# Feed-forward up-projection: two more slots by seven products, and the activation mixes put ahead of the first four scaled copies

## The chip, the cores and the metric

The kernel runs on one core of one Trainium2 chip. The metric is the device time of one execution in microseconds (us). TensorE (PE) multiplies matrices, VectorE (DVE), ScalarE (ACT) and GpSimd (POOL) work on tiles in SBUF or, all but POOL here, in the banks of PSUM that TensorE writes; SyncE (SP) issues the loads of weights. Each engine runs its own list of instructions in order and waits on semaphores for the others.

## The reference

A trunk of four layers takes 256 prompt rows and 8 x 8 sample rows, 320 in all, of width 1024. Each layer has a token mixer (RWKV-7, latent attention, gated DeltaNet, RWKV-7 again) and a gated feed-forward with a causal depthwise convolution of width 3. The change is in the feed-forward:

```
def conv_ffn(x, buf, p, l):
    u, buf_new = causal_conv(x @ p['ffn_w_up'][l], buf, p['ffn_conv_w'][l])
    u = u + p['ffn_conv_b'][l]
    return (jax.nn.silu(u[..., :D_FF]) * u[..., D_FF:]) @ p['ffn_w_down'][l], buf_new
...
        f, fb = conv_ffn(rmsnorm(x, nw[2]), ffn_conv[l], p, l)
        x = x + rmsnorm(f, nw[3])
```

`ffn_w_up` is 1024 x 5632 per layer (2816 gate columns, 2816 value columns), everything in float32.

## The kernel before

Activations lie transposed: `H` holds eight tiles of 128 channels x 320 rows (`NT` = 320, `HN` = 160 is half of it). The up weights of a layer come in 22 slots of 8 x 128 x 256 (1 MB), listed in `UP` (L546), value and gate in turn; a slot makes two output tiles of 128 channels. SP loads slots in order into four buffers (`NS` = 4) and reuses a buffer when the products of the slot four places earlier are done, so the slots 0 to 3 of a layer are loaded before its feed-forward begins.

A layer's feed-forward begins in `pe_first_tiles` (L376): the four tiles of slots 0 and 1 are multiplied with tiles of `H` that ScalarE made without the norm's factor, and TensorE takes the sum of squares in between. When ScalarE has `RS[:, 1]`, the factor 1/rms, three things follow on their engines:

- VectorE (`dve_ffn`, L886) scales `H` in place, eight times 128 x 320 (`dve_scale_h`, L397, with `H` and `RS` both in SBUF). Each waits until TensorE has used that tile unscaled, the last one until the first tiles are finished. Then it multiplies the four finished tiles by the factor on their way from PSUM to the convolution windows `XP` (L894, L895, signal `xp_first`). Then it makes the four mixes of `H` that the seven-product scheme needs (`mixes`, L583 to L588, 128 x 640 each, all operands in SBUF). Then the convolution (L928, L931), the gate (L906, L914, L916), and the sums that put together the seven products (L938 to L969) follow, slot by slot.
- GpSimd (`pool_ffn`, L864) waits for the factor and then makes four sums of quarters of each weight slot that goes by the scheme (`half_sums`, L569 to L574, 128 x 512 each, all operands in SBUF), as its load lands, at most four slots ahead (`NSUM`).
- TensorE multiplies slots that are not in `FASTS` directly, 16 products of 320 columns each (`pe_ffn`, L697), and those in `FASTS` by the scheme of Strassen and Winograd (`pe_fast_up`, L601): 28 products of 160 columns, seven groups of four, in the order m1, m6, m5, m7, m2, m3, m4. m1 needs `H` and the weights alone; m6, m5, m7 and m4 need a mix, m6, m5, m7 and m3 a sum of weights. m2 waits for ScalarE's copy of m1 (`s1c`, L807), m3 for VectorE's `tt` (L954), m4 for `c22` (L938, L939).

`FASTS` is `range(4, 22)`: slots 2 and 3 go directly. Results go to PSUM banks in a ring of six: `unread` (a result nobody reads), the four first tiles, the norm's sum, and again from the start. `bank` lets TensorE wait for the signal by which the earlier content was read: for the first tiles that is `xp_first`. ScalarE (`act_ffn`, L744) makes the first tap of the convolution (L771), then `s1c`, the gate's sigmoid (L790 to L794) and the tails (L780, L781) of each slot, in this order.

Of the kernel before, what the change touches and what calls it, by code (L numbers as in the profile page):

```python
# [22 lines left out]
MT = D // P  # L23
# [159 lines left out]
class Signals:  # L183
# [12 lines left out]
    def to(self, name, step, n=1):  # L196
        sem = SEMAPHORE_OF.get(name, name)
        self.count[sem] = self.count.get(sem, 0) + n
        self.found[name, step] = self.count[sem]
        return self.sem(sem), n  # L200

    def at(self, name, step):
        return self.sem(SEMAPHORE_OF.get(name, name)), (self.values[name, step] if self.values else 1)


def build(nc, io, values, layers=DEPTH):
    ctx = ExitStack()
    with ctx:
        sig = Signals(nc, ctx, values)
        to, at = sig.to, sig.at  # L210
# [15 lines left out]
        H = sb("h", [P, MT, NT])  # L226
# [166 lines left out]
        def dve_scale_h(dve, q, last):  # L393
            dve.wait_ge(*at("rstd", q))
            for m in range(MT):
                dve.wait_ge(*at(*(("h_raw_used", (q, m)) if m < 7 else last)))
                dve.tensor_tensor(H[:, m, :], H[:, m, :], RS[:, 1, :], ALU.mult).then_inc(*to("h", (q, m)))  # L397
# [103 lines left out]
        def pe_out(pe, q, keys, k, ready, rhs, c0=0):  # L501

            for c, slot_keys in enumerate(keys, c0):
# [34 lines left out]
        UMIX = arena(FM0, 4, 4, HN)  # L538
        DMIX = [arena(FM0 + 16 * HN + sum(4 * k // 2 * HN for _, k in DOWN_ROWS[:part]), 4, DOWN_ROWS[part][1] // 2, HN)
                for part in range(3)]  # L540
# [3 lines left out]
        S1C, U2, TT, VV = [HALFSUM[:, i, :] for i in (0, 1)], HALFSUM[:, 2, :], HALFSUM[:, 3, :], HALFSUM[:, 4, :]  # L544

        UP = [(c, half) for c in range(11) for half in range(2)]  # L546
        FASTS = range(4, 22)
        summed = [key for l in range(layers) for key in
                  [("up", l, UP[s][1], UP[s][0]) for s in FASTS] + [("down", l, c, part) for c in range(4) for part in range(3)]]
        sum_of = {key: i for i, key in enumerate(summed)}  # L550
# [25 lines left out]
        DVE_MIX, POOL_MIX = ("mix1", "mix2", "mix3", "mix4"), ("pmix1", "pmix2", "pmix3", "pmix4")  # L576

        def mixes(eng, names, dst, b1, b2, key):

            mix1, mix2, mix3, mix4 = names  # L580
            b11, b12, b21, b22 = b1[:, :, 0:HN], b1[:, :, HN:NT], b2[:, :, 0:HN], b2[:, :, HN:NT]
            t1, t2, t3, t4 = dst
            eng.tensor_tensor(t1, b12, b11, ALU.subtract).then_inc(*to(mix1, key))  # L583
            eng.tensor_tensor(t3, b12, b22, ALU.subtract).then_inc(*to(mix3, key))
            eng.wait_ge(*at(mix1, key))
            eng.tensor_tensor(t2, b22, t1, ALU.subtract).then_inc(*to(mix2, key))
            eng.wait_ge(*at(mix2, key))
            eng.tensor_tensor(t4, b21, t2, ALU.subtract).then_inc(*to(mix4, key))  # L588
# [16 lines left out]
        def pe_fast_up(pe, l, c, half):  # L605

            key = ("up", l, half, c)
            weight(pe, key)
            ops = operands(key, H[:, 0:4, :], H[:, 4:8, :], UMIX)
            made = {"m1": ("fa", ("c11", key)), "m6": ("fb", ("c12", key)), "m7": ("fd", ("c21", key))}  # L610
            place = {"m1": ("fa", 0), "m6": ("fb", 0), "m5": ("fb", 1), "m7": ("fd", 0), "m2": ("fa", 0), "m3": ("fb", 2), "m4": ("fd", 0)}
            read_first = {"m2": "s1c", "m3": "tt", "m4": "c22"}
            for step in PRODUCTS:
                if step in made:
                    bank(pe, (made[step][0], key), made[step][1])
                if step in read_first:
                    pe.wait_ge(*at(read_first[step], key))
                name, i = place[step]
                ps = of((name, key))[:, i * HN:i * HN + HN]
                if step in POOL_SUM:  # L620
                    pe.wait_ge(*at(POOL_SUM[step], key))
                if step in UP_MIX and (c, half) == UP[FASTS[0]]:
                    pe.wait_ge(*at(UP_MIX[step], ("up", l)))
                a, b = ops[step]
                for k in range(4):
                    ins = mm(pe, ps, a[:, k, :], b(k), k == 0 and step not in ("m2", "m4"), k == 3)
                ins.then_inc(*to(step, key))
            weight_used[key] = ("m4", key)
# [58 lines left out]
        def xp_ready(l, n):  # L687

            c, half, j, m = order[n]
            if n < 4:  # L690
                return [("xp_first", (l, half, m))]
            if n // 2 not in FASTS:
                return [("xp", (l, half, m))]
# [3 lines left out]
        def pe_ffn(pe, l):  # L697
# [11 lines left out]
            for n, (c, half, j, m) in enumerate(order):  # L709
                if n < 4:  # L710
                    continue
                if n // 2 in FASTS:
                    if j == 0:
# [30 lines left out]
        def act_ffn(act, l):  # L744
# [54 lines left out]
            for s in range(len(UP) + 1):  # L799
                if s >= 1:  # L800
                    first_taps(s - 1)
                if s in FASTS:
                    key = slot_key(l, s)
# [82 lines left out]
        def dve_ffn(dve, l):  # L886
            q = 4 * l + 2
            dve_scale_h(dve, q, ("up_done", (l, 1, 1)))
            dve.memset(XP[:, :, 0:2], 0.0).then_inc(*to("xp_zero", l))
            for n in range(4):  # L890
                c, half, j, m = order[n]
# [2 lines left out]
                dve.tensor_tensor(XP[:, n, 2:258], ps[:, 0:SEQ], RS[:, 1, 0:SEQ], ALU.mult)  # L894
                dve.tensor_tensor(sample_window(n)[:, :, 2:10], sample(ps[:, SEQ:NT]), sample(RS[:, 1, SEQ:NT]), ALU.mult)\  # L895
                   .then_inc(*to("xp_first", (l, half, m)))
            for m in range(MT):
                dve.wait_ge(*at("h", (q, m)))
            mixes(dve, DVE_MIX, [UMIX[:, i] for i in range(4)], H[:, 0:4, :], H[:, 4:8, :], ("up", l))
            dve.wait_ge(*at("xp_zero", l))  # L900

            def gate_product(n):
# [2697 lines left out]
```

## Time and profile before

| what | value |
|---|---|
| median of 3 runs | 2850.45 us (2849.91 to 2854.39) |
| the profiled execution, its time | 2845.86 us |
| its span, first to last instruction | 2844.2 us |
| TensorE busy | 2716.3 us, 96% of the span |
| VectorE busy | 1411.8 us, 50% |
| ScalarE busy | 1020.4 us, 36% |
| GpSimd busy | 900.5 us, 32% |
| mean granted TensorE clock | 0.988 |

The span is that of the profiled execution, and 1.7 us of its time lie outside it. Times in rows of a timeline count from the start of the span; the first column is the start, the second the duration. The trace holds two records for each float32 product of TensorE, and a few are missing. A share of busy time is a mean over the whole program; what a place costs is read from the timelines of that place, where an idle time stands in brackets with what ended it.

### The profile page before, as it was taken

How to read it: one execution, taken by the hardware profiler on the slowest of the kernel's cores; microseconds unless marked ns; L12 is line 12 of the kernel's file. 1: busy time of each engine (PE TensorE's matmuls, PEld its weight loads, DVE VectorE, ACT ScalarE, POOL GpSimd, SP SyncE). 2: the span in 40 equal slices, each digit the busy share in tenths (PEclk: the TensorE clock that was granted, in tenths of full speed). 3: DMA queues.
4: the chain of work that ended last, by engine and by line, in shares of the span. 5: the costliest groups of instructions: out<-in, count | busy, mean ns of one | idle time of the engine just before them, and what ended most of it. 6: DMA issues, size and time to landing. Idle time of an engine off the chain costs nothing.

```text
span 2844.2 us, 60997 instructions
## 1 busy us (share of the span) xinstructions
PE 2716.3 (96%) x23723; PEld 2248.8 (79%) x23723; DVE 1411.8 (50%) x3233; ACT 1020.4 (36%) x3033; POOL 900.5 (32%) x989
## 2 busy tenths in 40 slices
PE   7999999999999999999999889899998999999998
PEld 4779769997766668998766777669995679868997
DVE  7665546622243316633542565426616875546641
ACT  2233235422432225422655344325512133324531
POOL 0000117773213206774100002118671000115773
PEclk9999999999999999999999999999999999999999
DMA  5420124444233223443433003534442330123442
GB/s 157 157 76 6 39 75 148 135 143 111 81 109 91 76 79 119 134 143 119 130 106 110 6 6 107 168 110 147 135 140 72 119 118 5 25 71 124 134 145 73
DMA packets 356666, 287.97 MB, mean 101 GB/s; under 512 B 74700, under 2 KB 352764, under 8 KB 355996
## 3 DMA queue, kind: packets, MB, share of 16 engines
q1 hardware_dynamic: 337456, 267.03, 30.5%
q10 hardware_dynamic: 14828, 14.93, 1.6%
q8 instruction: 191, 3.13, 0.5%
q0 software_dynamic: 4096, 2.11, 0.4%
q14 instruction: 95, 0.78, 0.1%
HBM read 263.29 MB, written 20.73 MB: 100 GB/s over the span
## 4 chain that ended last, share of the span: by engine, by line
PE 89%; DVE 5%; issue 3%; ACT 2%; POOL 1%; DMA 0%; ACTq 0%; POOLq 0%; DVEq 0%
PE bank L362 85%; PE bank L3177 1%; PE bank L3200 1%; DVE post_scaled L478 0%; DVE x L481 0%; DVE arena L2849 0%; PE bank L1629 0%; POOL arena L1673 0%; DVE small L1444 0%; ACT squares L432 0%; DVE h L460 0%; DVE h L2008 0%; POOL rstd L421 0%; PE bank L1611 0%; PE bank L2310 0%
## 5 line engine op out<-in xcount | busy, mean ns | idle before, releaser
L362 PE MATMUL bank<-arena 128*128 128x160 f32 (+7 forms) x5898 | 762.9, 292 | 12.2 <-DVE arena L2772 5.1
L362 PE MATMUL bank<-arena,weights 128*128 128x160 f32 (+4 forms) x3376 | 707.5, 368 | 8.6 <-DVE arena L1433 6.6
L362 PEld LDWEIGHTS bank<-arena 128*128 128x128 f32 (+2 forms) x5898 | 662.2, 174 | 37.0 <-issue 14.4
L362 PEld LDWEIGHTS bank<-arena,weights 128*128 128x128 f32 (+2 forms) x3376 | 546.0, 188 | 148.2 <-issue 22.5
L362 PE MATMUL bank<-h,weights 128*128 128x320 f32 (+2 forms) x2576 | 567.9, 373 | 8.4 <-ACT h L447 8.4
L362 PEld LDWEIGHTS bank<-h,weights 128*128 128x128 f32 (+1 forms) x2576 | 431.3, 189 | 127.0 <-issue 17.4
L1673 POOL TENSOR_TENSOR arena<-arena,consts 128x256 f32<-128x256 f32 x30 | 22.9, 763 | 824.0 <-DVE arena L1996 578.3
L362 PE MATMUL bank<-h,arena 64*64 64x64 f32 (+3 forms) x3288 | 217.1, 238 | 2.1 <-DVE h L2008 1.7
L569 POOL TENSOR_TENSOR arena<-weights 128x512 f32<-128x512 f32 (+1 forms) x120 | 148.9, 1241 | 158.0 <-DMA weights<-ffn_w_up 70.0
L362 PEld LDWEIGHTS bank<-h,arena 64*64 64x64 f32 (+1 forms) x3288 | 190.9, 147 | 6.6 <-DVE h L2008 2.8
L771 ACT ACTIVATE bank<-arena,params 128x336 f32<-128x336 f32 x176 | 110.5, 634 | 120.2 <-issue 58.4
L571 POOL TENSOR_TENSOR arena<-arena,weights 128x512 f32<-128x512 f32 (+1 forms) x120 | 149.7, 1247 | 9.4
L572 POOL TENSOR_TENSOR arena<-weights 128x512 f32<-128x512 f32 (+1 forms) x120 | 148.1, 1234 | 0.0
L574 POOL TENSOR_TENSOR arena<-arena,weights 128x512 f32<-128x512 f32 (+1 forms) x120 | 148.0, 1233 | 0.0
L478 DVE SCALAR_TENSOR_TENSOR post_scaled<-h,params,rstd 128x320 f32<-128x320 f32 x64 | 42.2, 659 | 183.1 <-ACT rstd L441 183.1
L978 DVE TENSOR_TENSOR small<-bank,small 128x160 f32<-128x160 f32 x16 | 5.2, 325 | 257.4 <-ACT small L834 257.4
L3494 POOL DMA_DIRECT2D arena<-cache_mla_krope x128 | 68.6, 536 | 181.5 <-issue 181.3
L421 POOL TENSOR_TENSOR rstd<-rstd,squares 128x320 f32<-128x320 f32 x70 | 62.7, 896 | 145.9 <-ACT squares L432 141.4
L928 DVE SCALAR_TENSOR_TENSOR bank<-arena,params,bank 128x336 f32<-128x336 f32 x176 | 99.6, 566 | 15.4 <-ACT bank L771 15.2
L362 PE MATMUL bank<-squares,arena 64*128 64x128 f32 (+2 forms) x736 | 85.0, 293 | 8.0 <-ACT arena L3342 6.9
L362 PE MATMUL bank<-squares,consts 128*128 128x320 f32 (+3 forms) x264 | 77.1, 414 | 12.8 <-ACT squares L432 10.9
L2021 DVE TENSOR_TENSOR arena<-bank,consts 128x256 f32<-128x256 f32 x132 | 55.5, 424 | 66.4 <-PE bank L362 65.4
(370 smaller groups left out, 3637.1 us busy)
## 6 DMA issues: line engine op xcount, KB each, us to landing
weights<-ffn_w_up SPq DMA_DIRECT2D x88, 1024.0 KB, 5.1
weights<-ffn_w_down SPq DMA_DIRECT2D x32, 1024.0 KB, 5.1
weights<-rw_wrkv SPq DMA_DIRECT2D x24, 1024.0 KB, 5.0
weights<-gdn_w_in SPq DMA_DIRECT2D x24, 1024.0 KB, 5.4
arena<-cache_mla_latent SPq DMA_DIRECT2D x108, 128.0 KB, 2.3
weights<-ffn_w_down SPq DMA_DIRECT2D x16, 768.0 KB, 4.4
weights<-rw_wo SPq DMA_DIRECT2D x8, 1024.0 KB, 5.0
weights<-gdn_wo SPq DMA_DIRECT2D x8, 1024.0 KB, 5.5
```

The source lines that it names most:

```text
L362: return pe.matmul(out, lhsT, rhs, start=first, stop=last, skip_group_check=True)
L421: pool.tensor_tensor(RS[:, 0, :], SQ[:, 0, :] if m == 1 else RS[:, 0, :], SQ[:, m % 4, :], ALU.add)\
L478: dve.scalar_tensor_tensor(out=PS[:, m % 2, :], in0=H[:, m, :], scalar=par("norm_w", q * 8 + m), in1=RS[:, 1, :], op0=ALU.mult, op1=ALU.mu ...
L569: eng.tensor_tensor(s1, a21, a22, ALU.add).then_inc(*to(made["m5"], key))
L571: eng.tensor_tensor(s2, s1, a11, ALU.add).then_inc(*to(made["m6"], key))
L572: eng.tensor_tensor(s3, a11, a21, ALU.add).then_inc(*to(made["m7"], key))
L574: eng.tensor_tensor(s4, s2, a12, ALU.add).then_inc(*to(made["m3"], key))
L771: act.activation(tap_bank(l, n), XP[:, n % 4, 2:338], ACT.Identity, scale=par("ffn_conv_w", (l * 3 + 2) * 44 + half * FT + m), bias=par("f ...
L928: dve.scalar_tensor_tensor(out=tap_bank(l, n), in0=XP[:, n % 4, 1:337], scalar=w(1), in1=tap_bank(l, n), op0=ALU.mult, op1=ALU.add).then_i ...
L2021: dve.tensor_tensor(un["p"], of(("p", l, n, lev))[:, 0:256].rearrange("p (a b) -> p a b", a=4), const(f"low{lev}").unsqueeze(1).broadcast_ ...
L3177: ins = pe.transpose(ps[:, j * P:j * P + P], page_rows(b, 4 * g + j)[:, ct * P:ct * P + P], ident)
L3494: pool.dma_start(PGR[:, b % 2, j * ROPE:(j + 1) * ROPE], io["cache_mla_krope"][0][bass.ds(page, 1), :, :] .rearrange("a p c -> (a p) c")). ...
```

## The change

`FASTS` begins at 2: slots 2 and 3 of each layer go by the seven products too, in all eight slots. Slot 2 is then the first of the scheme, so its m1 is made to wait for the scaled `H` tile 3 and its m6 for tile 7. In `dve_ffn` the four mixes stand before the copies of the first four tiles and not behind them.

```
-        FASTS = range(4, 22)
+        FASTS = range(2, 22)
...
                 if step in read_first:
                     pe.wait_ge(*at(read_first[step], key))
+                if step in ("m1", "m6") and (c, half) == UP[FASTS[0]]:
+                    pe.wait_ge(*at("h", (4 * l + 2, 3 if step == "m1" else 7)))
                 name, i = place[step]
...
         def dve_ffn(dve, l):
             q = 4 * l + 2
             dve_scale_h(dve, q, ("up_done", (l, 1, 1)))
+            for m in range(MT):
+                dve.wait_ge(*at("h", (q, m)))
+            mixes(dve, DVE_MIX, [UMIX[:, i] for i in range(4)], H[:, 0:4, :], H[:, 4:8, :], ("up", l))
             dve.memset(XP[:, :, 0:2], 0.0).then_inc(*to("xp_zero", l))
             for n in range(4):
...
                    .then_inc(*to("xp_first", (l, half, m)))
-            for m in range(MT):
-                dve.wait_ge(*at("h", (q, m)))
-            mixes(dve, DVE_MIX, [UMIX[:, i] for i in range(4)], H[:, 0:4, :], H[:, 4:8, :], ("up", l))
             dve.wait_ge(*at("xp_zero", l))
```

The two places that the change moves, in layer 0 (the other layers have the same). First TensorE behind the first tiles, with the PSUM bank and the signals that a product waits for; `fast_weights` are GpSimd's sums, `fast_activations` the mixes, `fast_copies` is `s1c`, `fast_tiles` stands for VectorE's results. Before:

```order
L362 MATMUL bank0<-h,weights 128x320
L362 MATMUL bank4<-h,weights 128x320 [waits h,slot0]
L362 MATMUL bank4<-h,weights 128x320 [waits h] x7
L362 MATMUL bank5<-h,weights 128x320 [waits xp_first,slot0]
L362 MATMUL bank5<-h,weights 128x320 x7
L362 MATMUL bank6<-h,weights 128x320 [waits xp_first,slot1]
L362 MATMUL bank6<-h,weights 128x320 x7
L362 MATMUL bank7<-h,weights 128x320 [waits xp_first,slot1]
L362 MATMUL bank7<-h,weights 128x320 x7
L362 MATMUL bank0<-h,weights 128x160 [waits xp_first,slot2]
L362 MATMUL bank0<-h,weights 128x160 x3
L362 MATMUL bank1<-arena 128x160 [waits fast_activations,fast_weights,norm_rstd]
```

And with the change:

```order
L362 MATMUL bank0<-h,weights 128x320
L362 MATMUL bank4<-h,weights 128x160 [waits h,slot0]
L362 MATMUL bank4<-h,weights 128x160 x3
L362 MATMUL bank5<-arena 128x160 [waits fast_weights,fast_activations,h,xp_first]
L362 MATMUL bank5<-arena 128x160 x3
L362 MATMUL bank5<-arena 128x160 [waits fast_activations,fast_weights]
L362 MATMUL bank6<-arena 128x160 [waits fast_activations,fast_weights,xp_first]
L362 MATMUL bank4<-h,weights 128x160 [waits fast_copies]
L362 MATMUL bank5<-h,arena 128x160 [waits fast_weights,fast_tiles]
L362 MATMUL bank6<-arena,weights 128x160 [waits fast_activations,fast_tiles]
```

The first product on bank 5, which holds the first of the first tiles, stood eight products of 320 columns behind them; it now stands four products of 160 columns behind them and waits for four signals, `xp_first` among them.

Second VectorE from the scaling of `H` on. Before:

```order
L397 TENSOR_TENSOR h<-h,rstd 128x320 [waits h_raw_used,norm_rstd]
L397 TENSOR_TENSOR h<-h,rstd 128x320 [waits h_raw_used] x6
L397 TENSOR_TENSOR h<-h,rstd 128x320 [waits products]
L889 MEMSET arena 128x4x2
L894 TENSOR_TENSOR arena<-bank,rstd 128x256 [waits products]
L895 TENSOR_TENSOR arena<-bank,rstd 128x8x8
L583 TENSOR_TENSOR arena<-h 128x640 [waits h]
L584 TENSOR_TENSOR arena<-h 128x640
L586 TENSOR_TENSOR arena<-h,arena 128x640 [waits fast_activations]
L588 TENSOR_TENSOR arena<-h,arena 128x640 [waits fast_activations]
```

(L894 and L895 stand four times.) With the change:

```order
L397 TENSOR_TENSOR h<-h,rstd 128x320 [waits products]
L583 TENSOR_TENSOR arena<-h 128x640 [waits h]
L584 TENSOR_TENSOR arena<-h 128x640
L586 TENSOR_TENSOR arena<-h,arena 128x640 [waits fast_activations]
L588 TENSOR_TENSOR arena<-h,arena 128x640 [waits fast_activations]
L894 MEMSET arena 128x4x2
L899 TENSOR_TENSOR arena<-bank,rstd 128x256 [waits products]
L900 TENSOR_TENSOR arena<-bank,rstd 128x8x8
```

The mixes are now between the scaling and the copies. On GpSimd the list begins two slots, that is eight sums, earlier: its first sum still waits for the norm's factor, and for the load of slot 2 in place of slot 4.

## Rows read from the trace of the kernel before

**Rows 1.** The page: busy time of engines, and the chain that ended last.

```profile
PE 2716.3 (96%) x23723; PEld 2248.8 (79%) x23723; DVE 1411.8 (50%) x3233; ACT 1020.4 (36%) x3033; POOL 900.5 (32%) x989
...
PE 89%; DVE 5%; issue 3%; ACT 2%; POOL 1%; DMA 0%; ACTq 0%; POOLq 0%; DVEq 0%
```

**Rows 2.** Timeline of PE, layer 0, first tiles to the second seven-product slot.

```profile
424.00 24.94 PE L362 MATMUL bank<-h,weights 128*128 128x320 f32 x96
448.77 3.42 PE L362 MATMUL bank<-arena 128*128 128x160 f32 x24
...
456.38 3.42 PE L362 MATMUL bank<-arena 128*128 128x160 f32 x24
```

**Rows 3.** Stretches: length, busy PE, PEld, DVE, ACT, POOL, then PEclk, DMA share, GB/s.

```profile
414.00:425.20 11.20, 11.20 (x43) 7.92 (x42) 7.72 (x9) 5.85 (x14) 5.22 (x6) 1.00 0.00 1
425.20:430.50 5.30, 5.30 (x22) 3.72 (x21) 3.00 (x7) 0.51 (x5) 0.00 (x0) 1.00 0.00 0
...
430.50:560.00 129.50, 129.50 (x892) 124.43 (x891) 84.47 (x241) 68.68 (x234) 99.29 (x85) 1.00 0.45 147
```

**Rows 4.** Timeline of DVE, layer 0, from the scaling to the first convolution.

```profile
425.26 2.50 DVE L397 TENSOR_TENSOR h<-h,rstd 128x320 f32<-128x320 f32 x6 [3.40 <-ACT rstd L441]
428.50 0.49 DVE L397 TENSOR_TENSOR h<-h,rstd 128x320 f32<-128x320 f32 x1 [0.74 <-PE bank L362]
430.66 0.49 DVE L397 TENSOR_TENSOR h<-h,rstd 128x320 f32<-128x320 f32 x1 [1.66 <-PE bank L362]
431.08 0.41 DVE L894 TENSOR_TENSOR arena<-bank,rstd 128x256 f32<-128x256 f32 x1
...
431.41 0.21 DVE L895 TENSOR_TENSOR arena<-bank,rstd 128x64 f32<-128x64 f32 x1
...
432.93 0.82 DVE L583 TENSOR_TENSOR arena<-h 128x640 f32<-128x640 f32 x1
...
435.25 1.77 DVE L588 TENSOR_TENSOR arena<-h,arena 128x640 f32<-128x640 f32 x1
436.94 0.56 DVE L928 SCALAR_TENSOR_TENSOR bank<-arena,params,bank 128x336 f32<-128x336 f32 x1
```

**Rows 5.** Timeline of POOL, layer 0, the first weight sums.

```profile
434.84 1.50 POOL L569 TENSOR_TENSOR arena<-weights 128x512 f32<-128x512 f32 x1 [13.34 <-DMA weights<-ffn_w_up]
436.42 1.73 POOL L571 TENSOR_TENSOR arena<-arena,weights 128x512 f32<-128x512 f32 x1
438.11 1.27 POOL L572 TENSOR_TENSOR arena<-weights 128x512 f32<-128x512 f32 x1
```

**Rows 6.** Timelines of DVE and POOL, two SBUF inputs of 320 columns against GpSimd.

```profile
419.54 1.15 DVE L478 SCALAR_TENSOR_TENSOR post_scaled<-h,params,rstd 128x320 f32<-128x320 f32 x1
...
419.41 0.93 POOL L421 TENSOR_TENSOR rstd<-rstd,squares 128x320 f32<-128x320 f32 x1
```

**Rows 7.** Timelines of DVE and POOL, layer 2's mixer, two instructions back to back.

```profile
1757.59 1.13 DVE L2828 TENSOR_TENSOR arena<-arena 128x512 f32<-128x512 f32 x1 [1.50 <-PE bank L362]
1758.63 0.72 DVE L2828 TENSOR_TENSOR arena<-arena 128x512 f32<-128x512 f32 x1
1756.27 1.90 POOL L2892 TENSOR_TENSOR arena<-arena,consts 128x1024 f32<-128x1024 f32 x1
1758.11 0.70 POOL L2876 COPY arena<-arena 128x64 f32<-128x64 f32 x1
```

**Rows 8.** Timelines of ACT and DVE, layer 0, first taps and slot 4's sums.

```profile
439.36 1.18 ACT L771 ACTIVATE bank<-arena,params 128x336 f32<-128x336 f32 x2
...
449.71 0.29 ACT L807 ACTIVATE small<-bank 128x160 f32<-128x160 f32 x1
...
442.18 0.92 DVE L906 TENSOR_TENSOR bank<-arena,bank 128x336 f32<-128x336 f32 x2
...
451.43 0.32 DVE L952 TENSOR_TENSOR small<-bank,small 128x160 f32<-128x160 f32 x1
451.79 0.32 DVE L954 TENSOR_TENSOR small<-bank,small 128x160 f32<-128x160 f32 x1
...
453.02 0.21 DVE L939 TENSOR_TENSOR arena<-bank,small 128x64 f32<-128x64 f32 x1
```

**Rows 9.** Stretches around the long idle time of PE in layer 3's mixer.

```profile
2168.00:2173.40 5.40, 0.04 (x1) 0.02 (x1) 4.22 (x11) 1.00 (x2) 0.00 (x0) 0.78 0.00 0
...
2177.10:2181.40 4.30, 4.30 (x17) 2.94 (x19) 4.30 (x10) 0.00 (x0) 0.00 (x0) 0.51 0.00 0
```

More of the change, by code:

```diff
@@ L546, in build @@
         UP = [(c, half) for c in range(11) for half in range(2)]
-        FASTS = range(4, 22)
+        FASTS = range(2, 22)
         summed = [key for l in range(layers) for key in
@@ L617, in pe_fast_up @@
                     pe.wait_ge(*at(read_first[step], key))
+                if step in ("m1", "m6") and (c, half) == UP[FASTS[0]]:
+                    pe.wait_ge(*at("h", (4 * l + 2, 3 if step == "m1" else 7)))
                 name, i = place[step]
@@ L888, in dve_ffn @@
             dve_scale_h(dve, q, ("up_done", (l, 1, 1)))
+            for m in range(MT):
+                dve.wait_ge(*at("h", (q, m)))
+            mixes(dve, DVE_MIX, [UMIX[:, i] for i in range(4)], H[:, 0:4, :], H[:, 4:8, :], ("up", l))
             dve.memset(XP[:, :, 0:2], 0.0).then_inc(*to("xp_zero", l))
@@ L896, in dve_ffn @@
                    .then_inc(*to("xp_first", (l, half, m)))
-            for m in range(MT):
-                dve.wait_ge(*at("h", (q, m)))
-            mixes(dve, DVE_MIX, [UMIX[:, i] for i in range(4)], H[:, 0:4, :], H[:, 4:8, :], ("up", l))
             dve.wait_ge(*at("xp_zero", l))
```

## The prediction

> **What bounds the kernel now.** The page's busy times come first: TensorE works 96% of the span, and the chain of waits that ended last lies on it for 89% [rows 1]. What TensorE does less is therefore gained, and any wait put before it is paid, unless work elsewhere gives it back. In the feed-forward of layer 0 the stretches show TensorE busy for all of 129.50 us behind the first tiles, at the full granted clock (1.00, the 2.4 GHz level) [rows 3]; the four layers have the same picture, so I work out layer 0 and multiply by four.
>
> TensorE's timeline gives the size of a slot. The first group of m6, m5, m7 of slot 4 starts at 448.77, that of slot 5 at 456.38 [rows 2]: a slot by seven products takes 7.61 us, one of its seven steps 1.09, and slot 4 begins with its m1 at 448.77 - 1.09 = 447.68. From 424.00 to there lie 12 products of the first tiles and the 32 of slots 2 and 3, 44 in 23.68 us, 0.538 each. So the first tiles end at 430.46 and a direct slot takes 16 x 0.538 = 8.61.
>
> **What the change takes away.** Two slots at 8.61 - 7.61 = 1.00 us are 2.00 per layer, 8.0 us in all, 0.28% of the profiled 2845.86. That is the whole possible gain; 0.2% (5.7 us) is about what a measurement of this kernel can tell from no change. Any idle time of over 2.00 us per layer that TensorE gets turns it into a loss.
>
> **What it moves, first: GpSimd.** Before, GpSimd's first weight sum waited 13.34 us for slot 4's load, until 434.84 [rows 5]. Now the first sums are those of slots 2 and 3. Their loads are there: in the stretches from 414.00 to 430.50 the DMA moves nothing more, since the four buffers are full [rows 3]. So GpSimd begins as soon as it sees the factor, at about 425.3, the moment at which VectorE begins to scale `H` [rows 4]. It has eight sums to do in slots 2 and 3 and, from 434.84 on, four in slot 4, 1.27 us each when undisturbed [rows 5].
>
> **What two such engines do to each other.** Scaling and mixes read two operands from SBUF, and so do GpSimd's sums. The last mix, L588, took 1.77 us where L583, of the same shape, took 0.82 [rows 4]: GpSimd's L569 ran until 434.84 + 1.50 = 436.34, and L588 ended at 437.02, 0.68 later. GpSimd's next sum, L571, took 1.73 in place of 1.27: it ended at 438.15, so it worked from 436.88 on, 0.14 before L588's recorded end [rows 4, 5]. With 320 columns the same: L478 ended at 420.69, 0.35 behind the GpSimd instruction that ended at 420.34 [rows 6]. The two work in turns, one whole instruction each. They do so when VectorE's instructions stand back to back too: the first L2828 ended at 1758.72, 0.55 behind GpSimd's L2892 (1758.17); the GpSimd copy that was waiting ended at 1758.81, and the second L2828, which began at 1758.63, only at 1759.35 [rows 7]. So VectorE does not keep its turn through a run of instructions. One turn of each costs 1.27 + 0.35 - 0.14 = 1.48 us with a scaling and 1.27 + 0.68 - 0.14 = 1.81 with a mix, as long as GpSimd has sums to do.
>
> The Trainium skill's page "SBUF — State Buffer", section "Who interferes with whom", says that a VectorE instruction with two SBUF inputs and a GpSimd instruction that reads SBUF exclude each other, and that whoever comes first keeps the port for its whole instruction. The rows agree but for the last point, the 0.14 us; by the page's wording twelve turns would be 12 x 0.14 = 1.7 us longer per layer, and the sum below 2910 in place of 2903.
>
> **What it moves, second: VectorE.** The first scaling ends at 425.26 + 0.49 = 425.75; seven more turns of 1.48 bring the eighth to 436.1. (Tile 3 is scaled at 430.2, in time for m1 at 430.46.) Before, the eighth ended at 431.15, right behind the first tiles [rows 4]. Then four mixes at 1.81, beside GpSimd's eighth sum to its eleventh, end at 436.1 + 7.25 = 443.35. Only then come the copies of the first tiles. They read PSUM and are not disturbed: the first is done 0.54 after its start [rows 4], at 443.8.
>
> **TensorE's waits.** m6 of slot 2 needs its mix, and it needs bank 5, which the first of the first tiles holds until it is copied. The bank comes last. m1 ends at 430.46 + 1.09 = 431.55, m6 starts at 443.85: **12.3 us** idle.
>
> The rest of slot 2 follows VectorE. Four copies take 1.85 (431.08 to 432.93 [rows 4]), so the convolution starts at 445.1, 8.2 later than its 436.94 before [rows 4]. ScalarE's first taps of the second pair, 439.36 + 1.18 = 440.54 before [rows 8], end at 448.75, and `s1c` behind them at 449.0 (0.29 [rows 8]). m6, m5, m7 are done at 443.85 + 3.26 = 447.1, so m2 waits until 449.05: **1.95 us**. VectorE is through the second pair's convolution at 442.18 + 8.2 = 450.4 [rows 8] and needs 0.7 for `tt` (451.43 to 452.11 for slot 4 [rows 8]): m3 starts at 451.1 in place of 450.15, **0.95 us**. From L952 to `c22` it takes 453.23 - 451.43 = 1.8 [rows 8], so `c22` is there at 452.2, when m3 ends. m4 ends at 453.3.
>
> Slot 3 finds its banks, mixes and sums ready and takes 7.61: slot 4 begins at 460.9 in place of 447.68. That is 15.2 - 2.0 = **13.2 us** more per layer, **53 us** for four. Later slots run as before, behind a VectorE and a GpSimd that are no later relative to TensorE than they were. Loads of slots 6 and 7 come later by as much as TensorE, which hides them as before. Nothing gives the time back, since TensorE had no idle time there [rows 3].
>
> **The clock.** 12 us of idleness are new here. The nearest rows: after 5.40 us with TensorE almost idle, work went on from 2177.10 at a granted clock of 0.51, the 1.2 GHz level, for 4.30 us [rows 9]. Beginning at m6, such a stretch makes m6, m5, m7 end at about 449.3 and not 447.1, and m2 waits for `s1c` until 449.05 anyway. Cost: 0.2 us per layer if it lasts as there, taken as nothing; were it to last through m4, slot 2 would end some 2.5 us later, 10 us in all.
>
> **Sum.** 2845.86 + 53 = 2898.9 for an execution like the profiled one; that one lies 4.6 below the median of the runs, so the median becomes 2850.45 + 53 = **2903 us**. With the clock's upper bound, and the page's turns, it is 2910 to 2920.
>
> **The rivals.**
> - *VectorE keeps its turn through a run.* Then six scalings stay as they were, until 427.8; GpSimd gets in only where VectorE waits, at the last two scalings, and ahead of the first and the last mix. That puts the copies at 437.0 in place of 443.3, 6.2 earlier, and all that hangs on them: +7.0 per layer, 2878. Against it: rows 7. 10%.
> - *No collision*, for instance because GpSimd comes late. Mixes then end 3.04 behind 431.08 (three steps as L583 to L588 began, 2.32, and a last one of 0.72), the copies start at 434.1, 9.1 earlier: +4.1 per layer, 2867. Even so it is slower, by the bank and the convolution. Against it: the DMA's rest in rows 3. 5%.
> - *Faster.* The seven products of slot 2 find everything in time, and the 2.0 us per layer are kept: 2842. It decides at the copies: the first must be done by 431.55 for the whole gain, and what TensorE idles in slot 2 must be under 2.00 in all. For it: the mixes move ahead, and m6 could use its mix at 433.4 without a collision. Against it: even then the bank is free at 434.7 and the convolution is late. 2%.
> - *Between these*, with the second slot waiting too, or the clock low for longer: 2910 to 2925. 8%.
>
> That the change does not do what it says is excluded by the order of the instructions.
>
> **How the numbers follow.** My forecast has 75%. The range takes it with the clock's bound, and the first rival: 2875 to 2920; outside are no collision, faster, and part of the last. All cases but one are slower by over 0.2%: slower 0.96, same 0.02, faster 0.02.
>
> **What would show it.** In the changed kernel's timeline of layer 0: scalings of about 1.5 us each between GpSimd sums of about 1.7; mixes of 1.8 to 2; TensorE idle for about 12 us ahead of the second group of slot 2, ended by VectorE's first copy; two short waits, for ScalarE's copy and for VectorE, in the same slot; none in slot 3. It would be wrong if scalings run at 0.49 while GpSimd works, if the wait ahead of m6 is ended by a mix or a weight sum, or if TensorE makes up time behind slot 4.

## The result, and the profile after

| what | before | after |
|---|---|---|
| median of 5 runs each | 2849.91 us (2845.29 to 2854.39) | 2897.97 us (2897.29 to 2902.63) |
| the profiled execution | 2845.86 us | 2901.97 us |
| its span | 2844.2 us | 2900.3 us |
| mean granted TensorE clock | 0.988 | 0.979 |

The changed kernel takes 1.018 times as long (95% interval 1.0168 to 1.0191): slower, by 48 us between the medians. The two profiled executions lie 56.1 us apart. Of these, 2.8 arise before the first feed-forward: VectorE's scaling of `H` begins at 428.07 in layer 0, at 425.26 before [rows 4]. Times below are therefore counted from that start of the scaling, layer by layer.

The page of the changed kernel: busy times, the chain that ended last, and the costliest group of TensorE, which now has idle time before it.

```profile
PE 2723.3 (94%) x23915; PEld 2273.9 (78%) x23915; DVE 1466.2 (51%) x3289; ACT 1020.0 (35%) x3017; POOL 953.3 (33%) x1021
...
PE 86%; DVE 7%; issue 3%; ACT 2%; POOL 1%; DMA 0%; ACTq 0%; POOLq 0%; DVEq 0%
...
L362 PE MATMUL bank<-arena 128*128 128x160 f32 (+8 forms) x6090 | 802.3, 295 | 60.2 <-DVE arena L900 48.3
```

VectorE's share of the chain went from 5% to 7% [rows 1], its busy time rose by 54 us though it does little more work, and 48.3 us of TensorE's idle time end with one line of VectorE, L900: four times 12.1, once per layer. TensorE's busy time did not fall by the 8 us of the saved products but rose by 7.

The timeline of TensorE in the changed kernel, layer 0, from the last first tiles to m6 of slot 4 (start, duration, operation, in brackets the idle time before it and what ended it):

```profile
426.81 7.71 PE L362 MATMUL bank<-h,weights 128*128 128x320 f32 x32
446.60 6.28 PE L362 MATMUL bank<-arena 128*128 128x160 f32 x24 [12.09 <-DVE arena L900]
452.72 1.25 PE L362 MATMUL bank<-h,weights 128*128 128x160 f32 x8
453.83 1.35 PE L362 MATMUL bank<-h,arena 128*128 128x160 f32 x8
...
457.23 3.42 PE L362 MATMUL bank<-arena 128*128 128x160 f32 x24
...
464.83 3.42 PE L362 MATMUL bank<-arena 128*128 128x160 f32 x24
```

m6, m5, m7 of slot 2 start after 12.09 us of nothing and take 6.28 where those of slots 3 and 4 take 3.42. From 457.23 on a slot takes 7.60 and nothing waits. m6 of slot 4 starts 464.83 - 428.07 = 36.76 behind the scaling; before it was 448.77 - 425.26 = 23.51 [rows 2, 4]. That is **+13.25 us**, the same to 0.01 in all four layers of this execution, 53.0 in all, and none of it is given back by the end of the feed-forward.

The timelines of VectorE, with ScalarE's `s1c` (here L809) as the last line, and of GpSimd there, in the changed kernel:

```profile
428.07 10.80 DVE L397 TENSOR_TENSOR h<-h,rstd 128x320 f32<-128x320 f32 x8 [3.41 <-ACT rstd L441]
439.00 1.67 DVE L583 TENSOR_TENSOR arena<-h 128x640 f32<-128x640 f32 x1
440.59 1.88 DVE L584 TENSOR_TENSOR arena<-h 128x640 f32<-128x640 f32 x1
442.39 1.88 DVE L586 TENSOR_TENSOR arena<-h,arena 128x640 f32<-128x640 f32 x1
444.30 1.77 DVE L588 TENSOR_TENSOR arena<-h,arena 128x640 f32<-128x640 f32 x1
446.01 0.41 DVE L899 TENSOR_TENSOR arena<-bank,rstd 128x256 f32<-128x256 f32 x1
...
446.34 0.21 DVE L900 TENSOR_TENSOR arena<-bank,rstd 128x64 f32<-128x64 f32 x1
...
447.86 0.56 DVE L930 SCALAR_TENSOR_TENSOR bank<-arena,params,bank 128x336 f32<-128x336 f32 x1
...
453.45 0.32 DVE L956 TENSOR_TENSOR small<-bank,small 128x160 f32<-128x160 f32 x1
...
451.39 0.28 ACT L809 ACTIVATE small<-bank 128x160 f32<-128x160 f32 x1
```

```profile
428.11 1.57 POOL L569 TENSOR_TENSOR arena<-weights 128x512 f32<-128x512 f32 x1 [3.81 <-ACT rstd L441]
429.76 1.39 POOL L571 TENSOR_TENSOR arena<-arena,weights 128x512 f32<-128x512 f32 x1
431.12 1.51 POOL L572 TENSOR_TENSOR arena<-weights 128x512 f32<-128x512 f32 x1
432.60 1.51 POOL L574 TENSOR_TENSOR arena<-arena,weights 128x512 f32<-128x512 f32 x1
434.07 1.51 POOL L569 TENSOR_TENSOR arena<-weights 128x512 f32<-128x512 f32 x1
...
439.95 1.84 POOL L569 TENSOR_TENSOR arena<-weights 128x512 f32<-128x512 f32 x1
...
447.16 1.27 POOL L569 TENSOR_TENSOR arena<-weights 128x512 f32<-128x512 f32 x1
```

GpSimd's first sum starts 0.04 behind the first scaling. From there the two alternate: while VectorE scales, the sums start 1.35 to 1.65 apart, 1.48 in the mean ((439.95 - 428.11) / 8; undisturbed ones start 1.22 to 1.35 apart), mixes take 1.67 to 1.88 where an undisturbed one takes 0.82 [rows 4], and GpSimd is back at 1.27 for a sum as soon as VectorE reads PSUM (447.16). From the first scaling to the first copy, over eight scalings and four mixes, pass 446.01 - 428.07 = 17.9 us.

Stretches of the changed kernel (length, busy PE, PEld, DVE, ACT, POOL, then the granted clock of TensorE as PEclk, DMA share, GB/s):

```profile
430.46:444.00 13.54, 4.05 (x20) 2.92 (x18) 13.41 (x9) 0.00 (x0) 13.38 (x10) 0.80 0.47 155
444.00:448.00 4.00, 1.40 (x5) 1.40 (x6) 3.97 (x12) 1.42 (x5) 4.00 (x3) 0.50 0.00 0
448.00:452.00 4.00, 4.00 (x17) 4.00 (x16) 3.07 (x6) 2.32 (x9) 3.92 (x4) 0.50 0.00 0
452.00:456.00 4.00, 4.00 (x29) 3.88 (x28) 3.93 (x15) 3.18 (x13) 0.22 (x1) 0.97 0.00 0
```

When TensorE starts again at 446.60 it is granted 0.50, the 1.2 GHz level, until about 452; that is the nearly doubled time of m6, m5, m7.

### The profile page after: what moved, and what is told of

The parts are those of the page before. It is cut to its first block, busy times and chain, and to the rows that moved or that the text cites. A ratio compares the mean times of both kernels' runs of the same rounds, so it can differ in the third digit from the quotient of the medians.

```text
span 2900.3 us, 61529 instructions
## 1 busy us (share of the span) xinstructions
PE 2723.3 (94%) x23915; PEld 2273.9 (78%) x23915; DVE 1466.2 (51%) x3289; ACT 1020.0 (35%) x3017; POOL 953.3 (33%) x1021
## 4 chain that ended last, share of the span: by engine, by line
PE 86%; DVE 7%; issue 3%; ACT 2%; POOL 1%; DMA 0%; ACTq 0%; POOLq 0%; DVEq 0%
PE bank L362 82%; DVE h L397 1%; PE bank L3179 1%; PE bank L3202 0%; DVE post_scaled L478 0%; DVE x L481 0%; DVE arena L2851 0%; PE bank L1631 0%; POOL arena L1675 0%; DVE small L1446 0%; ACT squares L432 0%; DVE h L460 0%; ACT rstd L438 0%; DVE arena L586 0%; DVE arena L584 0%
## 5 line engine op out<-in xcount | busy, mean ns | idle before, releaser
L362 PE MATMUL bank<-arena 128*128 128x160 f32 (+8 forms) x6090 | 802.3, 295 | 60.2 <-DVE arena L900 48.3
L362 PEld LDWEIGHTS bank<-arena 128*128 128x128 f32 (+2 forms) x6090 | 700.8, 177 | 85.6 <-DVE arena L900 49.3
L362 PE MATMUL bank<-arena,weights 128*128 128x160 f32 (+4 forms) x3440 | 718.9, 367 | 8.6 <-DVE arena L1435 6.6
L362 PEld LDWEIGHTS bank<-arena,weights 128*128 128x128 f32 (+2 forms) x3440 | 556.4, 189 | 148.4 <-issue 23.9
L362 PE MATMUL bank<-h,weights 128*128 128x160 f32 (+2 forms) x2448 | 519.0, 363 | 8.4 <-ACT h L447 8.4
L362 PEld LDWEIGHTS bank<-h,weights 128*128 128x128 f32 (+1 forms) x2448 | 400.9, 189 | 106.8 <-issue 18.1
L362 PE MATMUL bank<-h,arena 64*64 64x64 f32 (+3 forms) x3352 | 228.0, 239 | 2.6 <-DVE h L2010 1.7
L569 POOL TENSOR_TENSOR arena<-weights 128x512 f32<-128x512 f32 (+1 forms) x128 | 162.6, 1271 | 160.3 <-DMA weights<-ffn_w_up 96.7
L571 POOL TENSOR_TENSOR arena<-arena,weights 128x512 f32<-128x512 f32 (+1 forms) x128 | 160.8, 1256 | 10.0
L574 POOL TENSOR_TENSOR arena<-arena,weights 128x512 f32<-128x512 f32 (+1 forms) x128 | 162.5, 1270 | 0.0
L572 POOL TENSOR_TENSOR arena<-weights 128x512 f32<-128x512 f32 (+1 forms) x128 | 162.5, 1269 | 0.0
L940 DVE TENSOR_TENSOR arena<-bank,small 128x96 f32<-128x96 f32 x160 | 41.0, 256 | 102.0 <-PE bank L362 102.0
```

Source lines behind the costliest of these rows:

```text
L362: return pe.matmul(out, lhsT, rhs, start=first, stop=last, skip_group_check=True)
L569: eng.tensor_tensor(s1, a21, a22, ALU.add).then_inc(*to(made["m5"], key))
L571: eng.tensor_tensor(s2, s1, a11, ALU.add).then_inc(*to(made["m6"], key))
L572: eng.tensor_tensor(s3, a11, a21, ALU.add).then_inc(*to(made["m7"], key))
L574: eng.tensor_tensor(s4, s2, a12, ALU.add).then_inc(*to(made["m3"], key))
L940: dve.tensor_tensor(XP[:, n % 4, 2 + HN:258], ps[:, 0:SEQ - HN], add[:, 0:SEQ - HN], op)
```

## Experiments

What these are to separate: the theory says that GpSimd's earlier sums take turns with VectorE's scalings and mixes (most of the loss), that the PSUM bank and the convolution behind the late copies are the rest, and that clock and order are worth nothing. Rivals: the copies behind the mixes are the cause by themselves, the half clock is, or TensorE is late whenever the scheme starts at the third slot. "The fifth slot" is slot 4. Its m3 starts 4.35 behind its m6, so 27.86 us behind the start of the scaling in the kernel before and 41.11 in the changed one; the lag below is this number. Each version is set beside runs of the kernel before on the same chip (medians 2846.1 for the first four, 2846.7 for the next four, 2846.9 for the last), the changed kernel beside those of the result.

| version | median, us | ratio to before (95%) | lag, us |
|---|---|---|---|
| changed kernel | 2897.97 | 1.018 (1.0168 to 1.0191) | 41.11 |
| 1 sums behind the mixes | 2871.13 | 1.0095 (1.0074 to 1.0116) | 33.17 to 34.54 |
| 2 copies first | 2897.75 | 1.0182 (1.0165 to 1.0199) | 40.48 |
| 3 order alone | 2849.40 | 1.0009 (0.9999 to 1.0018) | 28.23 |
| 4 TensorE kept at work | 2903.34 | 1.0196 (1.0178 to 1.0213) | 41.14 (layer 0: 42.54) |
| 5 third slot's sums early | 2864.97 | 1.0062 (1.0046 to 1.0077) | 32.28 |
| 6 and the chain ahead | 2860.14 | 1.0044 (1.0029 to 1.006) | 31.05 |
| 7 from the fourth slot on | 2851.85 | 1.0016 (1.0007 to 1.0025) | 29.75 (layer 0: 31.42) |
| 8 and the chain ahead | 2845.38 | 0.9997 (0.9988 to 1.0006) | 27.62 |
| 9 and `s1c` earlier | 2839.81 | 0.9976 (0.9966 to 0.9986) | 26.85 |

**1. GpSimd's sums behind the mixes.** One line of the changed kernel: GpSimd waits for the last mix and no longer only for the factor.

```
         def pool_ffn(pool, l):
-            pool.wait_ge(*at("rstd", 4 * l + 2))
+            pool.wait_ge(*at("mix4", ("up", l)))
```

> GpSimd waits for the last mix, and not for the norm's factor, before its first weight sum; all else as in the changed kernel. Collision theory: scalings at 0.49 us, the eighth done 5.9 us behind the start of scaling, mixes at 0.82, copies begin about 9.0 us behind that start (18.0 in the changed kernel). m6 then waits for the second weight sum, some 2.6 us behind the last mix: TensorE idle about 5.3 us in place of 12.1. Slot 4 comes 4.1 us per layer later than in the kernel before (13.25 in the changed one), 5.7 if the clock falls again: 2866 to 2873 us. Rival, the order of mixes and copies and the bank cost the time and the collision only goes along with it: over 2890.

Timelines of TensorE, VectorE and GpSimd in this version, layer 2:

```profile
1934.27 6.25 PE L362 MATMUL bank<-arena 128*128 128x160 f32 x24 [5.71 <-POOL arena L571]
...
1922.11 2.50 DVE L397 TENSOR_TENSOR h<-h,rstd 128x320 f32<-128x320 f32 x6 [3.41 <-ACT rstd L441]
...
1928.14 0.83 DVE L583 TENSOR_TENSOR arena<-h 128x640 f32<-128x640 f32 x1
...
1931.37 1.27 POOL L569 TENSOR_TENSOR arena<-weights 128x512 f32<-128x512 f32 x1 [13.01 <-DVE arena L588]
```

Six scalings are back at 2.50 us, a mix at 0.83, a sum at 1.27, and the loss fell from 48 to 25 us with the same work on every engine. So the collision is the larger half of the loss: 6.6 to 7.9 us of the 13.25 per layer in this version, in which the sums come late. It is not the loads that slow VectorE: while these mixes ran (1928.14 to 1931.29) the DMA moved 350 GB/s, and in the changed kernel it moved nothing during the first slow scalings (428.07 to 430.46). Now the sums are what m6 waits for. The half clock, which the changed kernel hid, showed here: m6, m5, m7 took 4.90 to 6.25 us, the granted clock was 0.50 from 1934.30 to 1938.00 in layer 2, and the lag of the four layers is not one number but four.

**2. Copies first.** The scheme still begins at the third slot, and the mixes go back behind the copies.

```
             dve_scale_h(dve, q, ("up_done", (l, 1, 1)))
-            for m in range(MT):
-                dve.wait_ge(*at("h", (q, m)))
-            mixes(dve, DVE_MIX, [UMIX[:, i] for i in range(4)], H[:, 0:4, :], H[:, 4:8, :], ("up", l))
...
                    .then_inc(*to("xp_first", (l, half, m)))
+            for m in range(MT):
+                dve.wait_ge(*at("h", (q, m)))
+            mixes(dve, DVE_MIX, [UMIX[:, i] for i in range(4)], H[:, 0:4, :], H[:, 4:8, :], ("up", l))
```

> Slots 2 and 3 by seven products as in the changed kernel, but the four copies stand ahead of the mixes again, as in the kernel before. Collision theory: the scalings still take 10.8 us, the copies follow undisturbed, the mixes take turns with GpSimd behind them; m6 waits for its mix in place of the bank, at nearly the same moment, and the convolution begins at the same moment: 2896 to 2901 us, no change that can be measured. Rival, the order costs it: TensorE idle falls by several us per layer, 2860 to 2880.

Timeline of TensorE in this version, layer 0:

```profile
444.10 5.61 PE L362 MATMUL bank<-arena 128*128 128x160 f32 x24 [11.12 <-DVE arena L586]
```

The wait is ended by a mix in place of a copy, about 1 us earlier, and the time is the changed kernel's.

**3. The order alone**: the scheme from the fifth slot on, as in the kernel before, and the mixes ahead of the copies. Set beside the changed kernel:

```
-        FASTS = range(2, 22)
+        FASTS = range(4, 22)
...
-                if step in ("m1", "m6") and (c, half) == UP[FASTS[0]]:
-                    pe.wait_ge(*at("h", (4 * l + 2, 3 if step == "m1" else 7)))
```

> The kernel before with the mixes ahead of the copies, slots 2 and 3 direct. Collision theory: GpSimd has no sum to do until slot 4 has landed, so the four mixes run at 0.82 us each, the convolution begins about 0.9 us earlier than before, and the direct slot 2 finds its second bank free just when it wants it: 2850 us, no change. Rival, the order costs it: the second tile of slot 2 waits 3 us or more for its bank, 2862 us or more.

No change that can be told: the mixes ahead of the copies are neither the cause nor a help. (The lag is 0.37 longer.)

**4. TensorE kept at work in the wait.** Behind m1 of slot 2 TensorE makes 20 products of constants into a bank that is free; they add work and serve nothing else.

```
                 ins.then_inc(*to(step, key))
+                if step == "m1" and (c, half) == UP[FASTS[0]]:
+                    pe.wait_ge(*at("rstd_ln", 4 * l + 2))
+                    spare = of(("norm", 4 * l + 2))
+                    for _ in range(20):
+                        mm(pe, spare[:, 0:NT], ones, C[:, 0:NT], True, True)
```

> The changed kernel with 20 products of 320 columns on constants, into the bank of the norm's sum, between m1 and m6 of slot 2 of each layer: work of no use that fills 10.8 us of TensorE's wait. If VectorE's chain sets the end of slot 2, the granted clock stays at 1.00, m6, m5 and m7 take 3.3 us in place of 6.1, and the two waits that I forecast appear, 1.9 us for ScalarE's copy and 2.0 for VectorE: 2896 to 2900 us, no change. Rival, the low clock is what slot 2 pays: 2.9 us per layer less, 2886 to 2889.

Timeline of TensorE in this version, layer 1, and below it a stretch there:

```profile
1102.61 10.93 PE L362 MATMUL bank<-consts 128*128 128x320 f32 x40
1114.89 3.53 PE L362 MATMUL bank<-arena 128*128 128x160 f32 x24 [1.35 <-DVE arena L905]
1120.01 1.35 PE L362 MATMUL bank<-h,weights 128*128 128x160 f32 x8 [1.59 <-ACT small L814]
1122.11 1.35 PE L362 MATMUL bank<-h,arena 128*128 128x160 f32 x8 [0.75 <-DVE small L961]
```

```profile
1118.50:1123.00 4.50, 2.25 (x14) 2.01 (x15) 3.69 (x10) 4.37 (x14) 2.01 (x2) 1.00 0.00 0
```

At full clock m6, m5, m7 take 3.53 again, and in the place of the lost time stand the two waits forecast, for ScalarE's `s1c` and for VectorE's `tt`, of 1.59 and 0.75 us of idle time where 1.9 and 2.0 were expected. The lag is 41.14 beside 41.11: in the changed kernel the half clock only filled waits that were there anyway. (In layer 0 the clock fell behind the two waits, to 0.74 from 453 to 457, and cost 1.4 us.) The median, 2903.3, lies above the 2896 to 2900 expected; the lags account for 1.4 us of that, and for the rest the traces show no cause inside the feed-forwards.

**5. Only the third slot's sums early.** GpSimd makes them before the factor is there, and the others behind the mixes.

```
         def pool_ffn(pool, l):
-            pool.wait_ge(*at("rstd", 4 * l + 2))
...
             for s in FASTS:
+                if s == FASTS[0] + 1:
+                    pool.wait_ge(*at("mix4", ("up", l)))
                 half_sums(pool, slot_key(l, s), POOL_SUM)
```

> The changed kernel, but GpSimd makes the four sums of slot 2 as soon as its squares are done, without waiting for the norm's factor, and waits for the last mix before the sums of slot 3. Only the first scaling can collide, and the weight sums are ready long before m6, so m6 waits for the first copy alone: TensorE idle 3.2 us (5.7 when the sums came behind the mixes). If the convolution of the first tiles sets the end of slot 2, slot 4 comes 4.1 us per layer later than in the kernel before all the same (5.3 to 6.7 there): some 16 us slower than before, ratio 1.006. If m6's start sets it, 2.5 us per layer better than with the sums behind the mixes: 3 us later per layer, ratio 1.004.

Timeline of TensorE in this version, layer 0, and below it the first line of the same place in layer 1:

```profile
434.72 3.53 PE L362 MATMUL bank<-arena 128*128 128x160 f32 x24 [3.26 <-DVE arena L901]
439.84 1.35 PE L362 MATMUL bank<-h,weights 128*128 128x160 f32 x8 [1.59 <-ACT small L809]
441.94 1.35 PE L362 MATMUL bank<-h,arena 128*128 128x160 f32 x8 [0.75 <-DVE small L957]
```

```profile
1094.33 5.20 PE L362 MATMUL bank<-arena 128*128 128x160 f32 x24 [3.26 <-DVE arena L901]
```

With the collision gone but for one sum beside the first scalings, which delays nothing behind them, and with slot 2's sums in time, each layer still loses 32.28 - 27.86 = 4.42 us. In layer 0 these are 3.26 for the bank that the first copy frees, then 1.59 and 0.75 for the engines behind the late convolution, and some 0.27 at each of the three restarts (from m6 to m2 pass 439.84 - 434.72 = 5.12: the 3.26 that three groups take at full clock, and 1.59 + 0.27), together 6.4, against 2.00 saved. In layers 1 to 3 the granted clock fell (0.63 to 0.66 over the 3.26 us from the start of m6), and the slower groups fill the wait of 1.59; the lag is the same. This is the rival "no collision" of the prediction, with its 4.1. The other 41.11 - 32.28 = 8.83 us of the changed kernel's lag are the collision's.

**6. The chain ahead.** Version 5, and for slots 2 and 3 ScalarE makes `s1c` ahead of the previous slot's taps, VectorE makes `u2`, `tt` and `c22` ahead of its convolution.

```
+            if 2 in AHEAD:
+                s1c(2)
             for s in range(len(UP) + 1):
+                if s in AHEAD and s > 2:
+                    s1c(s)
                 if s >= 1:
                     first_taps(s - 1)
...
             for s in range(1, len(UP) + 1):
-                conv(2 * s - 2)
-                conv(2 * s - 1)
+                if s not in AHEAD:
+                    conv(2 * s - 2)
+                    conv(2 * s - 1)
...
+                if s in AHEAD:
+                    dve.wait_ge(*at("m7", key))
+                    dve.wait_ge(*at("tt", key))
+                    last_half(2 * s + 1, "c22", key, fd, TT, ALU.add)
+                    conv(2 * s - 2)
+                    conv(2 * s - 1)
```

> As the run with early sums, and in slots 2 and 3 ScalarE's copy s1c stands ahead of the first taps of the slot before, and VectorE's u2, tt and c22 ahead of its convolution. If the convolution chain was what held slot 2 behind m6, m2, m3 and m4 no longer wait, slot 2 ends 3.2 us late and slot 3 runs with little waiting: slot 4 comes 1.1 to 2.5 us per layer later than before (4.1 without this), ratio 1.002 to 1.004. If something else held it, no change against the run with early sums.

Timeline of TensorE in this version, layer 0, and below it a stretch there:

```profile
433.66 5.20 PE L362 MATMUL bank<-arena 128*128 128x160 f32 x24 [3.26 <-DVE arena L911]
438.70 1.25 PE L362 MATMUL bank<-h,weights 128*128 128x160 f32 x8
```

```profile
433.00:437.00 4.00, 3.34 (x14) 3.34 (x15) 3.93 (x14) 1.87 (x7) 3.72 (x3) 0.64 0.72 241
```

The two waits are gone, but the gain is 1.2 us per layer where about 1.6 to 3 were expected. Behind the same 3.26 of idleness as in version 5 the clock fell here in all four layers (0.64 in the stretch shown), with no wait behind it that would hide it, and m6, m5, m7 took 438.70 - 433.66 = 5.04 us to the start of m2 and not 3.26: 1.8 of the gain went there. With the bank's wait left, the third slot loses by this way too.

**7. From the fourth slot on.** The kernel before with one slot more, and GpSimd behind the mixes.

```
-        FASTS = range(4, 22)
+        FASTS = range(3, 22)
...
-            pool.wait_ge(*at("rstd", 4 * l + 2))
+            pool.wait_ge(*at("mix4", ("up", l)))
```

> The kernel before with slot 3 alone added to the scheme, copies ahead of the mixes, GpSimd's sums behind the last mix. The direct slot 2 covers the mixes and sums, so m6 does not wait; m2, m3 and m4 wait for ScalarE and VectorE, which are still at the first tiles, 2.8 us together, against 1.0 saved: slot 4 1.8 us per layer later, 7 us slower, ratio 1.0025. If slot 2's cover is all that was missing, 1.0 us per layer is gained: ratio 0.9986.

Timeline of TensorE in this version, layer 1:

```profile
1098.21 3.42 PE L362 MATMUL bank<-arena 128*128 128x160 f32 x24
1103.25 1.35 PE L362 MATMUL bank<-h,weights 128*128 128x160 f32 x8 [1.61 <-ACT small L807]
1105.36 1.35 PE L362 MATMUL bank<-h,arena 128*128 128x160 f32 x8 [0.75 <-DVE small L954]
```

The bank's wait, the mixes and the sums are no longer in the way, but the two waits remain: +1.89 per layer in three layers, 3.56 in layer 0, where the granted clock fell behind the waits, to 0.73 from 450 to 454.

**8. And the chain ahead**, as in 6, for this slot alone (`AHEAD = (3,)`).

> As the run that begins at slot 3, and in slot 3 s1c stands ahead of the first taps, u2, tt and c22 ahead of the convolution. Then no product of slot 3 waits, the 1.0 us per layer is kept and later slots have slack for it: slot 4 1.0 us per layer earlier than before, 4 us faster, ratio 0.9986, the only version that beats the kernel before. If VectorE has no room for slot 3's sums at that place, the wait moves to slot 4 and the time is that of the kernel before or more.

Timelines of TensorE, and of ScalarE, in this version, layer 0:

```profile
439.96 3.42 PE L362 MATMUL bank<-arena 128*128 128x160 f32 x24
443.89 1.35 PE L362 MATMUL bank<-h,weights 128*128 128x160 f32 x8 [0.50 <-ACT small L805]
...
441.75 0.48 ACT L795 ACTIVATE arena<-arena 128x336 f32<-128x336 f32 x1
...
442.91 0.38 ACT L829 ACTIVATE arena<-bank 128x256 f32<-128x256 f32 x1
443.17 0.23 ACT L830 ACTIVATE arena<-bank 128x64 f32<-128x64 f32 x1
...
443.52 0.32 ACT L805 ACTIVATE small<-bank 128x160 f32<-128x160 f32 x1
```

0.24 per layer gained, not the 1.00 hoped for. One wait is left, and ScalarE's list shows why: `s1c` (L805) stands behind the tails and copies that follow the sigmoid's last step (441.75), though m1 had been done when m6 started, at 439.96. I had put it ahead of the next taps alone.

**9. And `s1c` earlier on ScalarE**, behind the sigmoids of the gate and ahead of tails and copies.

```
             for s in range(len(UP) + 1):
-                if s in AHEAD and s > 2:
-                    s1c(s)
...
                     gate_sigmoids(s // 2 - 1)
+                if s + 1 in AHEAD:
+                    s1c(s + 1)
                 if s >= 1:
                     tails(s - 1)
```

> The version that starts the scheme at the fourth slot with its chain ahead, and now with ScalarE's copy of m1 of that slot (s1c) put ahead of ScalarE's six tails and copies of the third slot's tiles, behind the gate's sigmoids. If ScalarE's place for s1c was all that was left: no wait ahead of m2, the time from the start of the scaling to m3 of the fifth slot falls from 27.62 to about 27.1 (the wait of 0.50 less), at best 26.9 (27.86 less the 1.00 of one slot), and the whole by 2 to 3 us against that version, to about 1 us per layer under the kernel before (some 2843 beside 2846.7), which is hardly more than can be told from no change. Rival, VectorE or ScalarE has no room: the wait appears one place later (ahead of m3, m4, or in the fifth slot) and the time stays at 27.6. A granted clock that falls in that stretch would show nothing here, since no idle time is left.

Timelines of TensorE and ScalarE in this version, layer 0, and below them a stretch there:

```profile
440.68 3.42 PE L362 MATMUL bank<-arena 128*128 128x160 f32 x24
443.94 1.25 PE L362 MATMUL bank<-h,weights 128*128 128x160 f32 x8
...
442.86 0.28 ACT L805 ACTIVATE small<-bank 128x160 f32<-128x160 f32 x1
```

```profile
440.00:444.00 4.00, 4.00 (x32) 4.00 (x31) 3.90 (x12) 3.87 (x15) 3.92 (x4) 1.00 0.76 248
```

No wait, full clock, and a lag of 26.85: the whole 1.00 of one slot is kept, 27.86 - 26.85 = 1.01 in each layer, 4.0 us in all. This version beats both kernels: 0.9976 of the one before (0.9966 to 0.9986), 7.1 us between the medians. The interval is 4.0 to 9.7 us, so the 4.0 of the feed-forward are its lower end. For the other 3 the traces show no cause: between this profiled execution and that of the kernel before, the stretches outside the feed-forwards, which no edit touches, differ by up to 1.9 us each and 1.3 in all, and over all versions one such stretch differs by up to 4. Only the 4.0 are shown to come from the edit.

## Why the prediction was right

The median came out 5 us under the forecast of 2903, well within the range. Step by step:

- **GpSimd's sums come at once: right.** Its first sum starts 0.04 behind the first scaling, in every layer, as read from the loads that were already there [rows 3].
- **Turns of one instruction each, at 1.48 and 1.81: right.** Sums start 1.48 apart in the mean beside scalings (single ones 1.35 to 1.65). The mixes start 1.59 to 1.91 apart, 1.77 in the mean (444.30 - 439.00 over three). Rows 7, two back-to-back instructions of which the second was stopped, carried over to runs of eight and four; the rival in which VectorE keeps its turn falls. The page "SBUF — State Buffer" of the Trainium skill, section "Who interferes with whom", has such a pair exclude each other for whole instructions; that agrees. By its wording turns do not overlap, which would have made them 1.27 + 0.35 = 1.62; the rows have 1.48 in the mean, so here the measurement decides.
- **The first copy releases m6: right**, and not a mix or a sum. Its end was put 18.54 behind the start of the scaling and came at 446.55 - 428.07 = 18.48; the idle time was put at 12.3 and is 12.09. Versions 1 and 5 show what it is made of: without the collision 5.7 us remain if the sums come last, 3.26 if the bank does.
- **Two short waits in slot 2: right in cause, nearly hidden in the trace.** They were put at 1.95 and 0.95, reckoned from start to start with groups at full clock. Version 4 brings them out, as 1.59 and 0.75 of idle time; reckoned like the forecast they are 1120.01 - 1114.89 - 3.26 = 1.86 and 1122.11 - 1120.01 - 1.09 = 1.01. In the changed kernel the slow m6, m5, m7 outlast the first wait: in layer 0 `s1c` is ready at 451.67 and m2 starts at 452.72. Of the second only layer 1 has an idle time left, 0.35.
- **The clock: the one term that was mis-sized.** I took the stretch at half clock to last as in rows 9, 4.30 us, with m6, m5, m7 ending at 449.3 where full clock gives 447.1, 5.45 behind their start. In the changed kernel it lasted until about 452 (449.2 on the clock of the trace before), and the three groups took 6.12 us in layer 0, 5.62 to 6.27 over the layers. Nor was the idleness in rows 9 just the 5.40 named: in the timeline of the kernel before, one product of 0.40 and another 3.29 of idle time follow before work went on at 2177.10. The cost was nothing nonetheless, but with some luck: the overrun past `s1c` was up to 1.1 us where 0.2 was taken, and it cost nothing because the wait for VectorE's `tt` stood right behind it. In layer 2 it used up that wait and made m3 start 0.13 later behind the scaling than in layer 1; m4 was only 0.02 later. Where no such waits stood behind it, it did cost: 1.8 us per layer in version 6.
- **Nothing given back later, later slots unchanged: right.** +13.2 forecast, +13.25 measured, in slot 4 and at the end of the feed-forward.
- **Sum: right to 0.1 us per layer**; 53 forecast, 53.0 measured inside the four feed-forwards. The medians differ by 48 and the profiled executions by 56, with runs of one kernel spread over 9.1 us before and 5.3 after; in each of the two traces the four feed-forwards agree to 0.01. Only one execution of each kernel was traced, so that the spread of the runs lies outside the feed-forwards is likely, not shown.

The scheme's saving itself is real: 7.60 us per slot in place of 8.61, also in slot 3 of the changed kernel, and version 9 keeps it whole. What failed in the change is the start, two slots after a norm: in slot 2 the bank, the mixes and the convolution's results are due before they are there, even when the sums come in time and nothing collides (version 5).

## What to carry to other kernels

When a change lets an engine start earlier, look at what else reads SBUF in that stretch: eight more sums of 1.27 us, begun 9.5 us earlier on an engine that was idle, trebled the time of VectorE's scalings and more than doubled that of its mixes. A scheme that saves a microsecond of products per slot must find not only its inputs ready but every small step between its products (a copy, a sum) in the right place of each engine's list; take the waits off one by one and read which engine ends the next. And an idle time of TensorE that is filled by a slower clock looks like work: compare a group's duration with that of its neighbours before believing that nothing waits.

## What the runs showed that I had not expected

- Whether the clock falls after the same idleness differs, within one execution of one program. Behind 3.26 us of idle time ended by the same copy, m6, m5, m7 took 3.53 us at a granted 1.00 in layer 0 of version 5, and 5.20 in its other three layers and in all four of version 6. Behind the two waits of 1.6 and 0.75 in versions 4 and 7 it fell in layer 0 alone. What decides is left open: the layers run the same instructions there.
- In version 1 the lag of the four layers was 33.17, 34.20, 34.54 and 33.77, where every other version has layers alike to 0.02 or one that differs.
- In version 2 the mixes, now behind the copies, still collided: GpSimd had eight sums beside the scalings, and its next four were there when VectorE came back to SBUF: the mixes took 1.25 to 1.88.
